# Differential attention's scores as three fp32r products in place of one float32 product

### What does this kernel compute?

```python
def diffattn_prep(q, k, v, q_norm_w, k_norm_w, rope):
    qh = rmsnorm(q.reshape(bsz, n, B_HEADS, 2, B_QK), q_norm_w)
    kh = rmsnorm(k.reshape(bsz, n, B_HEADS, 2, B_QK), k_norm_w)
    ...                                    # rotation by position
def attend(q, k, v, lam):
    s = jnp.einsum('bhmqd,bhmkd->bhmqk', q, k, preferred_element_type=jnp.float32) * (B_QK ** -0.5)
    p = jax.nn.softmax(s, axis=-1)
    w = p[:, :, 0] - lam * p[:, :, 1]
    return jnp.einsum('bhqk,bhkv->bhqv', w.astype(v.dtype), v)
```

### Which lines change?

ScalarE now copies the turned queries and keys to fp32r as high parts, into rows 4 and 5 of `YB` (the operand buffer of the branch's output, its heads 4 to 7 not yet written), and VectorE subtracts these from the turned values in PSUM for the low parts, into rows 6 and 7. A score tile becomes six fp32r products: high by high, high by low, low by high, each for both maps. The banks of the turned tiles are free only after the low part. Since the heads 4 to 7 of `YB` now hold queries and keys, the output of pair 2 is moved behind pair 3's scores, and pair 3 of the first layer has its own buffers for the outputs.

```diff
-        b_qt = [tm(2560 + 1024 * a, [2, 512]) for a in range(2)]
+        def b_high(a, c):
+            return YB[c][:, 4 + a]
+        def b_low(a, c):
+            return YB[c][:, 6 + a]
...
+        b_yt_last = [tm(2560 + 512 * g, [4, 128]) for g in range(2)]
+        def b_y(l, p, g):
+            return b_yt_last[g] if l == 0 and p == 3 else b_yt[b_group(l, p, g) % 2]
...
         def b_out_slot(l, p, g):
             if p == 3:
                 return (72, 74)[g] if l == 0 else 58
+            if p == 2:
+                return (67, 71)[g] if l == 0 else 54
...
         # TensorE, slot_b
-                    P.wait_ge(act_step, ("b_qk", l, pj[0], a))
+                    P.wait_ge(act_step, ("b_qk", l, pj[0], a, "k"))
+                    P.wait_ge(dve_step, ("b_low", l, pj[0], a, "k"))
...
-                    for m in range(2):
-                        t = mm(bank(2 + m)[:, 0:nk], b_qt[a][64 * m:64 * m + 64, 0, 128 * t_:128 * t_ + 128],
-                               b_qt[a][64 * m:64 * m + 64, 1, 0:nk])
+                    own = slice(128 * t_, 128 * t_ + 128)
+                    for step, (x, y) in enumerate(((b_high(a, 0), b_high(a, 1)), (b_high(a, 0), b_low(a, 1)), (b_low(a, 0), b_high(a, 1)))):
+                        for m in range(2):
+                            t = mm(bank(2 + m)[:, 0:nk], x[64 * m:64 * m + 64, own], y[64 * m:64 * m + 64, 0:nk], step == 0, step == 2)
...
-                            free[6 + c] = act_step, ("b_qk", l, p, a)
+                            free[6 + c] = dve_step, ("b_low", l, p, a, x)
...
         # ScalarE, slot_b and branch_b
+                    if pg[0] == 2:
+                        A.wait_ge(pe_step, ("b_s", l, 3, 3 + 4 * pg[1]))
...
-                            act(b_qt[a][:, c, z0:512], bank(6 + c)[:, z0:512], ACT.Copy, ("b_qk", l, p, a))
+                            act(b_high(a, c)[:, z0:512], bank(6 + c)[:, z0:512], ACT.Copy, ("b_qk", l, p, a, x))
...
         # VectorE, branch_b, behind slot_b of the slot
+                    if (a := B_QK[l].get(n % B_PER[l])) is not None:
+                        for c, x in enumerate("qk"):
+                            z0 = t0 if x == "q" else 0
+                            D.wait_ge(act_step, ("b_qk", l, n // B_PER[l], a, x))
+                            tt(b_low(a, c)[:, z0:512], bank(6 + c)[:, z0:512], b_high(a, c)[:, z0:512], ALU.subtract,
+                               ("b_low", l, n // B_PER[l], a, x))
```

More of the change, by code:

```diff
@@ L1058, in slot_b @@
                     for i in range(4):
-                        t = turned(bank(6)[:, 128 * i:128 * i + 128], b_yt[b_group(l, *pg) % 2][:, i])
+                        t = turned(bank(6)[:, 128 * i:128 * i + 128], b_y(l, *pg)[:, i])
                     t.then_inc(*pe_step.mark(("b_yt", l, *pg)))
@@ L2070, in slot_b @@
                     k = b_group(l, pj[0], pj[1] // 4)
-                    if i == 0 and k >= 2:
+                    if i == 0 and l == 0 and pj[0] == 3:
+                        A.wait_ge(dve_step, ("b_yo", l, 2, pj[1] // 4))
+                    elif i == 0 and k >= 2:
                         A.wait_ge(pe_step, ("b_yt", l, *((pj[0] - 1, pj[1] // 4) if l == 0 else (pj[0] - 2, 0))))
-                    y = b_yt[k % 2][:, i]
+                    y = b_y(l, pj[0], k - (2 - l) * pj[0])[:, i]
                     act(y, bank(5)[:, 128 * i:128 * i + 128], ACT.Square, scale=128.0 ** -0.5, accum_out=colC[:, 44 + 4 * (k % 2) + i:45 + 4 * (k % 2) + i])
@@ L2111, in branch_b @@
                                 A.wait_ge(pe_step, ("b_s", l, p - 1, B_NT[l] * (a + 1) - 1))
+                            else:
+                                A.wait_ge(projected, ("m_value", l, "a", 7))
                             z0 = t0 if x == "q" else 0
-                            act(b_qt[a][:, c, z0:512], bank(6 + c)[:, z0:512], ACT.Copy, ("b_qk", l, p, a))
+                            act(b_high(a, c)[:, z0:512], bank(6 + c)[:, z0:512], ACT.Copy, ("b_qk", l, p, a, x))
                     if n and b_chunk(l, n - 1)[2] == 3 and (b_chunk(l, n - 1)[1] != "q" or l == 0):
@@ L2918, in slot_b @@
                         a, t_, nk = b_tile(l, 4 * g + i)
-                        stt(b_yt[k][:, i], b_yt[k][:, i], small[:, 40 + i:41 + i], b_z[p % 2][:, t_, a], ALU.mult, ALU.mult, ("b_yo", l, p, g))
+                        y = b_y(l, p, g)[:, i]
+                        stt(y, y, small[:, 40 + i:41 + i], b_z[p % 2][:, t_, a], ALU.mult, ALU.mult, ("b_yo", l, p, g))
             def chunk_b(l, n):
@@ L2945, in branch_b @@
             def branch_b(l):
+                t0, N = lay(l)
                 li = 0.8 - 0.6 * math.exp(-0.3 * l)
```

### What did one profiled run look like?

One profiled execution on the slowest core, in us unless ns is written; L12 is line 12 of the kernel. 1 busy time (PEld: TensorE's weight loads), 2 busy tenths in 40 slices (PEclk: granted clock), 3 DMA queues, 4 the chain that ended last, 5 costly groups with the idle time before them and its releaser, 6 DMA issues.

```text
span 2236.2 us, 34827 instructions
## 1 busy us (share of the span) xinstructions
PE 2212.4 (99%) x14398; PEld 1946.5 (87%) x14398; DVE 1352.0 (60%) x2588; ACT 1046.5 (47%) x1994; POOL 276.3 (12%) x299
## 2 busy tenths in 40 slices
PE   8999999999999999999999999999999999999998
PEld 7888878999978888878899999999988888988887
DVE  6644523566755243466465776557777876667875
ACT  5543422345442232355443555445466554466553
POOL 0000000222201022100002221120210110120110
PEclk9999999999999999999999999999999999999999
DMA  8522244221223222235343223445434545324554
GB/s 314 186 94 79 73 150 171 76 77 58 76 96 149 95 76 94 85 132 170 114 142 135 83 95 114 170 169 211 151 114 148 192 172 187 130 95 151 189 173 148
DMA packets 55534, 298.07 MB, mean 133 GB/s; under 512 B 9344, under 2 KB 16256, under 8 KB 24208
## 3 DMA queue, kind: packets, MB, share of 16 engines
q1 hardware_dynamic: 53040, 291.62, 36.6%
q10 hardware_dynamic: 2336, 4.23, 0.8%
HBM read 292.65 MB, written 3.44 MB: 132 GB/s over the span
## 4 chain that ended last, share of the span: by engine, by line
PE 91%; DVE 6%; ACT 2%; DMA 1%; issue 1%; POOL 0%; SPq 0%; DVEq 0%; ACTq 0%
PE PS L638 87%; PE PS L642 4%; DVE TM L2521 1%; ACT TM L1747 1%; DVE wl L2540 1%; DVE wl L2542 0%; DVE colS L2529 0%; ACT TMG L1747 0%; DVE colS L3112 0%; DMA raw<-in_wpk 0%; DMA Y<-factors_d 0%; DVE HY L2529 0%; DVE TM L2690 0%; DVE TMG L2529 0%; ACT HY L1747 0%
## 5 line engine op out<-in xcount | busy, mean ns | idle before, releaser
L638 PE MATMUL PS<-HY,wh 128*128 128x512 f32 (+3 forms) x4944 | 1280.0, 342 | 5.7 <-DVE HY L2529 1.8
L638 PEld LDWEIGHTS PS<-HY,wh 128*128 128x128 f32 (+2 forms) x4944 | 847.8, 189 | 121.2 <-issue 10.0
L638 PE MATMUL PS<-HY,wl 128*128 128x256 f32 (+1 forms) x3000 | 923.9, 308 | 0.0
L638 PEld LDWEIGHTS PS<-HY,wl 128*128 128x128 f32 x3000 | 566.3, 189 | 30.0
L2540 DVE TENSOR_TENSOR wl<-raw,wh 128x1280 fp32r<-128x1280 f32 (+1 forms) x238 | 347.1, 1458 | 385.3 <-ACT wh L1757 385.2
L638 PE MATMUL PS<-wh,HY 128*128 128x256 f32 (+1 forms) x2468 | 527.4, 306 | 0.2
L1747 ACT ACTIVATE TM<-PS 128x512 f32<-128x512 f32 (+3 forms) x399 | 197.0, 509 | 525.1 <-PE PS L638 415.4
L638 PEld LDWEIGHTS PS<-wh,HY 128*128 128x128 f32 x2468 | 405.9, 191 | 19.7 <-ACT TM L1747 0.8
L1757 ACT ACTIVATE wh<-raw 128x1280 fp32r<-128x1280 f32 (+2 forms) x246 | 295.7, 1202 | 245.0 <-PE PS L638 164.8
L638 PE MATMUL PS<-wl,HY 128*128 128x256 f32 (+1 forms) x1234 | 373.5, 303 | 0.0
L2542 DVE TENSOR_TENSOR wl<-raw,wh 128x768 fp32r<-128x768 f32 (+1 forms) x238 | 251.1, 1055 | 0.0
(11 more groups left out here) (196 smaller groups left out, 1701.8 us busy)
## 6 DMA issues: line engine op xcount, KB each, us to landing
raw<-in_wpk SPq DMA_DIRECT2D x233, 1024.0 KB, 4.8
raw<-in_wpk SPq DMA_DIRECT2D x32, 704.0 KB, 4.0
TM<-in_wpk SPq DMA_DIRECT2D x6, 1024.0 KB, 16.2
Y<-factors_d ACTq DMA_DIRECT2D x16, 256.0 KB, 6.1
X<-in_xin SPq DMA_DIRECT2D x1, 2048.0 KB, 14.8
Y<-in_wpk SPq DMA_DIRECT2D x2, 1024.0 KB, 20.0
Y<-bias_d SPq DMA_DIRECT2D x4, 512.0 KB, 10.1
raw<-in_wpk SPq DMA_DIRECT2D x3, 512.0 KB, 3.6
```

The source lines that it names most:

```text
L638: return P.x.matmul(o, l, r, start=start, stop=stop)
```

### How fast was the old version?

| what | value |
|---|---|
| profiled execution: time, span | 2238.18 us, 2236.2 us |
| PE busy | 2212.4 us (99%) |
| DVE busy | 1352.0 us (60%) |
| ACT busy | 1046.5 us (47%) |
| chain that ended last | PE 91%, DVE 6%, ACT 2% |
| granted TensorE clock | 9 tenths or more in all 40 slices |
| stretch 424 to 640 us (first layer's branch) | PE busy 215.57, DVE 145.94, ACT 108.67 us |
| stretch 1240 to 1400 us (second layer's branch) | PE busy 159.11, DVE 108.80, ACT 85.83 us |
| DVE TENSOR_TENSOR `TM<-PS,TM`, 52 of 92 of 128x512 | median 683 ns |

### What happened to the run time?

New time over old: 1.004, so close to no change.

| | before | after |
|---|---|---|
| median | 2237.24 us (five runs, 2235.76 to 2239.12) | 2247.68 us (five runs, 2244.22 to 2248.22) |
| profiled execution: time, span | 2238.18, 2236.2 us | 2244.22, 2242.4 us |
| mean granted TensorE clock | 1.000 | 0.997 |
| DVE busy | 1352.0 us | 1367.6 us |
| TensorE's waits for VectorE's writes of `HY` | 2.2 us | 11.9 us |

The ratio is 1.004 (95% interval 1.0026 to 1.0055): the kernel became 10.4 us slower by the medians and 6.2 us by the spans of the two profiles.

What follows compares the result with a forecast made beforehand. The prediction took TensorE to bound the kernel where the change acts, busy 159.11 of 160 us of the second layer's branch. Its terms, -8 + 10 + 1, made about 3 to 4 us slower: 2241 us, between 2232 and 2263.

Steps and rivals of the forecast that it cites:

- The wait: Second layer, first score at slot 11: TensorE stands 2.5 us for VectorE's low parts, four times, plus 10 us.
- The step that failed: the clock: Second layer's four waits: each priced at its own 2.5 us, plus 10 us in all, with no term for TensorE's clock.
- The products: Score tiles, both layers: six overlapping fp32r products save 0.25 us per wide pair, minus 8 us for 32; 16 small nearly level.
- The danger: Score tiles: fp32r halves do not overlap, 1.4 us a wide pair, plus 0.3 us instead of minus 0.25; about 2263 us.
- The better way: Score tiles: six products run without float32's switching costs at about 0.7 us and VectorE's waits overlap others; about 2229 us.
- The first layer: First layer's branch: two slots between turn and score leave room; 1 us allowed for turns delayed by VectorE's longer list.

### Why the time went up: one place in VectorE's program, and a clock that the wait cost

**The main cause.** The subtractions that make the low parts were put behind a weight conversion in VectorE's program, in the one slot of the second layer where the score follows a slot later. TensorE stood 2.4 to 2.5 us for them, four times, 9.9 us in all. With only their place in the second layer changed, ahead of the conversion, the same kernel took 2233.0 us, under the 2236.93 us of the kernel before that was run beside it, and 14.7 us under the change as made: the 9.9 us of waiting and the 4.8 us of slow clock behind it. The amount of VectorE's work, 32 more subtractions, was not the main trouble; what is left of it are 1.1 us of waits in the first layer and one wait that grew by 1.2 us.

**The wait: right.** The prediction read from the old trace that the conversion ends at 1310.5 us, that two subtractions follow, and that a score due at 1309.06 us would start 2.5 us late, four times. The trace after shows 2.40, 2.50, 2.50 and 2.50 us. This term gave the forecast its direction.

**The step that failed: the clock.** The prediction took the wait at its own length. Behind three of the four waits the granted clock fell from 1.00 to about 0.5, so TensorE ran at 1.2 in place of 2.4 GHz for some 3 us, and each time about 1.6 us was lost: 4.8 us that no term of the sum had. With products that nobody needs run in place of the wait the clock stayed at 1.00, the time between two pairs' first scores shrank from 48.06 to 46.63 us, and the kernel took 2243.19 us, while the score started no earlier and the transfers were about the same. The Trainium skill, "TensorE: Matmul & The Clock Gate", Part 1, says that an idle TensorE goes to 1.2 GHz and a busy one to 2.4; the trace agrees on both levels (0.51 and 1.00), and the third wait, of the same 2.50 us, shows that the fall does not follow each time. With the same four waits it came behind the last two when the products were float32, and behind the first two when the products of one map stood before those of the other; what decides it stays open.

**The products: right in kind, a little too good.** The prediction had the row halves overlap and a tile of 512 columns save 0.25 us, 8 us for 32 of them, with the 16 smaller tiles level. The large ones save 0.17 us (1.06 to 0.90) and the small ones 0.08 us (0.63 to 0.55): 6.7 us in all. That the small ones are held by their weight loads, the prediction's reason for counting them as level, no run shows. Putting float32 products back, with all waits kept, cost 5.3 us by the medians. That the halves overlap was shown by running all six products in the same 64 rows: 1.58 us in place of 0.90.

**The two ways out that were named.** The danger, fp32r halves that do not overlap, did not come. Its tile was sized about right: 1.4 us, where the run with all products in the same rows took 1.58. The terms given for it (0.3 us for each of 32 tiles, 10 and 1 us) come to 2258 us and not to the stated 2263; that run took 2280.5 us, since the small tiles grew too (0.55 to 0.90 us) and more clock was lost. The better way, tiles of 0.7 us without switching costs of float32 and hidden waits, 2229 us, did not come either: a tile took 0.90 us and the waits were not hidden. That float32 has such costs no run shows.

**The first layer: right.** Two slots lie there between turn and score, and no score waits. The subtractions delay the maps' difference on VectorE, and TensorE waits 1.1 us for it, in three waits of up to 0.4 us; the prediction allowed 1 us. That branch still became 3.4 us shorter.

**The sum.** -6.7 for the products, +9.9 for the waits, +4.8 for the clock and +1.1 for the first layer give +9.1 us; the spans of the two profiles differ by 6.2 us and the medians by 10.4 us. Of the 2.9 us between 9.1 and the spans, 1.2 us lie between the two branches, where a wait for a copy by VectorE shrank from 1.3 to 0.2 us; in the run that took one map after the other, with VectorE's work as after the change, it was 1.3 us again, so it is not the change that shortened it. Another 1.1 us lie behind the second branch and 0.5 us in the first; these were not traced. The 4 us between spans and medians have the size of the spread in the second block's feed-forward stage, which the change does not touch; that they lie there in the timed runs was not shown. Without the clock the measured terms come to +4.3 us, where the prediction had 3 to 4 and so 2241 us: the products gave 1.3 us less than forecast, and the waits were as forecast. The measured median stands 6.7 us above the forecast and inside its range, whose upper part was meant for the other danger; that it also held the lost clock was luck.

### What carries over to other kernels?

A new operation on an engine with idle time is not free; what counts is where it stands in that engine's fixed program, and what in front of it waits for a third engine. Here the same subtractions cost 9.9 us of waiting behind a conversion that waits for ScalarE, and none of it ahead of it. A wait of the engine that bounds the kernel should be priced with what its clock may lose behind it: 1.6 us more on a wait of 2.5 us here, in three of four cases.

### What did the runs show of the hardware?

Products in the two halves of TensorE's rows overlapped in both program orders that were tried: six fp32r products of 64 rows and 512 columns took 0.90 us alternating, 0.91 us map by map, and 1.58 us when all stood in the same rows. The Trainium skill, "TensorE: Matmul & The Clock Gate", Part 3, says that TensorE has a window in which it pulls a weight load for a row group without conflict ahead of products under way; the run map by map agrees, as the other half's first weight load starts 0.01 us behind the first half's. The Trainium skill says in the same Part that the products themselves keep their program order; this run shows otherwise: its products start in pairs of the two halves, 0.01 us apart, though three of one half stand first in the program.

The pace of an untouched stage is not the same in all executions, at a granted clock of 1.00. In the second block's feed-forward stage twelve pairs of products take 4.16 us in the trace after the change and 4.24 us in that of the kernel with the low parts ahead of the conversion. The two ends of these stretches, after the change:

```profile
2110.11 0.28 PE L652 MATMUL PS<-HY,wl 128*128 128x256 f32 x1
...
2114.27 0.28 PE L652 MATMUL PS<-HY,wl 128*128 128x256 f32 x1
```

and with the low parts ahead of the conversion:

```profile
2105.56 0.28 PE L652 MATMUL PS<-HY,wl 128*128 128x256 f32 x1
...
2109.80 0.28 PE L652 MATMUL PS<-HY,wl 128*128 128x256 f32 x1
```

All that follows the second layer's branch took 852.5 us in the first of these traces and 857.8 us in the second. What sets the pace stays open.
